# T set up from PSUM, a third plain projection tile, and a new tile order in a hybrid RWKV-7 / MLA / PEER block

### Which function is being tuned?

```
xn = RMSNorm(x)                       # 512 tokens, width 1024
p  = xn @ w_in                        # r, k, v (512 each), wd, ad (64 each), gd (160), q_down 384, kv_down 256, k_pe 32, gates 2 x 1024
p_mix = p_rw + rw_mu * (p_prev - p_rw)               # token shift of r, k, v, wd, ad, gd
w = -softplus(-(w0 + tanh(wd) @ w2)) - 0.5; decay = exp(-exp(w)); a = sigmoid(a0 + ad @ a2); g = sigmoid(gd) @ g2
kk = k * k_k / norm; k = k * (1 + (a - 1) * k_a)
step: sa = state @ -kk; state = state * decay + sa (kk * a)^T + v k^T; y = state @ r        # delta rule, 8 heads of 64
y_a = (groupnorm(y) + (r.k.r_k) v) * g @ rw_w_o
y_b = causal attention of 8 heads, q and k from low ranks, RMS-normed per head, with a shared rotary key, @ mla_w_o
h   = x + (sigmoid(gA) * y_a + sigmoid(gB) * y_b) @ w_out
out = h + PEER(RMSNorm(h))            # product keys, 8 heads x 16 experts of 16384 per token, rows gathered from HBM
```

### What was edited?

1. *Plain tile.* k1 joins `PLAIN` and is multiplied in fp32 after k0. The splits for gd0, gd1 and k2 are made ahead of the plain shifts.
2. *Order.* `TILES` ends v0 kpe v1 q0 v2 q1 v3 q2 instead of kpe q0 v0 q1 v1 q2 v2 v3, with what hangs on the names moved along.
3. *Spreading.* The scan goes from k3 to r0, kp_own from r2 to kv0, kk_rows to kv1, at, bt and kt to v1, v2 and q0, k_neg to kpe. The second lora products go ahead of k3. On ScalarE the sigmoids of gd go ahead of the first lora outputs, and the sines from r3 to ahead of Tanh.
4. *g product.* g2b and sg are padded with zeros to 128 rows (four memsets on GpSimd at its start).
5. *T from PSUM.* VectorE writes the level-1 part straight from PSUM, one half into `TmT`, the other into a new buffer `Mt`; adds the identity to both; and transposes both into `Tm`. ScalarE brings `Mt` across the partition halves into `TmT` (`side_home`). In the inverse as well, `turned_over` writes the second half to `Mt` and `side_home` brings it home.
6. *Levels.* GpSimd cuts level 2 of a group after the group's identity additions (`m_out`), then zeroes q_bd, then cuts level 4 of all groups, level 8 of all groups, and so on.
7. *MLA pieces.* `down_sums` stands on TensorE behind the first group's B products; qd is normed at g = 0, kvd at 1, kpe at 2, and kpe is rotated at 3.

```diff
-TILES = "wa k0 k1 gd0 gd1 k2 r0 k3 r1 kv0 r2 kv1 r3 kpe q0 v0 q1 v1 q2 v2 v3".split()
+TILES = "wa k0 k1 gd0 gd1 k2 r0 k3 r1 kv0 r2 kv1 r3 v0 kpe v1 q0 v2 q1 v3 q2".split()
-PLAIN = ["wa", "k0"]
+PLAIN = ["wa", "k0", "k1"]
+    Mt = [k.view(kb, [GP // 2, C]) for kb in (28, 54)]
...
             project_plain(1, range(2, KT))
+            project_plain(2, range(KT))
...
-                if name == "k3":
-                    pe.wait_ge(sw_ready, 2)
-                    pe.wait_ge(a_ready, 2)
-                    lora_pairs(2)
...
                     last.then_inc(g_done, 1)
+                    pe.wait_ge(sw_ready, 2)
+                    pe.wait_ge(a_ready, 2)
+                    lora_pairs(2)
...
-            down_sums()
             pe.wait_ge(kpe_out, 1)
...
+                if g == 0:
+                    down_sums()
                 pe.wait_ge(ak_out, 2 * g + 2)
...
-                (kv_columns, kpe_columns, kpe_swap, lambda: None)[g]()
+                (lambda: None, kv_columns, kpe_columns, kpe_swap)[g]()
...
-                pe.wait_ge(level_ready, g * len(A_level) + level + 1)
+                pe.wait_ge(level_ready, n + 1)
```

```diff
+            split_hi(NPL + 2)
+            act.wait_ge(ang_ready, 2)
+            for table, angle in ((k.sin, folded[0]), (k.cos, folded[1])):
+                for t in range(TT):
+                    last = act.activation(table[rope, t * P:(t + 1) * P], angle[QUARTER[t]], ACT.Sin)
+                last.then_inc(rope_ready, 1)
             act.wait_ge(mix_done, 1)
             act.activation(wa[0:64], wa[0:64], ACT.Tanh).then_inc(tw_ready, 1)
...
+            def side_home(src, g, count):
+
+                act.wait_ge(m_out, count)
+                for e in range(2):
+                    last = act.activation(sides(TmT, g, 1)[HALF[e]], src[HALF[1 - e]], ACT.Copy)
+                last.then_inc(tt_out, 1)
...
+                if g == 0:
+                    down_deviations()
+                side_home(Mt[0], g, g + 1)
                 act.wait_ge(KV_done, g + 1)
...
+                if 0 <= n - LAG - 1 < NX:
+                    m = n - LAG - 1
+                    side_home(Mt[m % 2], m % GR, GR + m + 1)
```

```diff
-                dve.transpose(flat(sides(dst, g, 0)), flat(sides(src, g, 0)))
-                for e in range(2):
-                    last = dve.transpose(flat(sides(dst, g, 1)[HALF[e]]), flat(sides(src, g, 1)[HALF[1 - e]]))
-                return last
+                dve.transpose(flat(dst[0]), flat(src[0]))
+                return dve.transpose(flat(dst[1]), flat(src[1]))
...
+                    level1 = level_mask("level1_t", slice(0, P), GP // 2)
+                    if half == 0:
+                        dve.tensor_tensor(sides(TmT, g, 0), unit_part(2, half, 1), level1, ALU.mult)
+                    else:
+                        dve.tensor_tensor(Mt[0], unit_part(2, half, 1), level1, ALU.mult)
                     dve.tensor_tensor(sides(AabT, g, half), unit_part(2, half, 1), level_mask("strict", slice(0, P), GP // 2), ALU.mult).then_inc(ab_out, 1)
...
-                link(dve.tensor_tensor(group(Tm, g), group(AabT, g), level_mask("level1_t", slice(0, P), GP), ALU.mult))
                 identity = fold.unsqueeze(1).to_broadcast([P, GP // 2, C])
-                dve.tensor_tensor(sides(TmT, g, 0), sides(Tm, g, 0), identity, ALU.add)
-                for e in range(2):
-                    last = dve.tensor_tensor(sides(TmT, g, 1)[HALF[e]], sides(Tm, g, 1)[HALF[1 - e]], identity[HALF[1 - e]], ALU.add)
-                last.then_inc(tt_out, 1)
-                dve.wait_ge(tt_out, g + 1)
-                turned_over(Tm, TmT, g).then_inc(t_out, 1)
+                dve.tensor_tensor(sides(TmT, g, 0), sides(TmT, g, 0), identity, ALU.add)
+                dve.tensor_tensor(Mt[0], Mt[0], identity, ALU.add).then_inc(m_out, 1)
+                dve.wait_ge(m_out, g + 1)
+                turned_over((sides(Tm, g, 0), sides(Tm, g, 1)), (sides(TmT, g, 0), Mt[0])).then_inc(t_out, 1)
...
-                if g == GR - 2:
+                if g == GR - 1:
 
                     dve.wait_ge(mla_pe, MLA_PE["kpe_swap"])
```

```diff
+            for rows in (slice(32, 64), HALF[1]):
+                pool.memset(g2b[rows], 0.0).then_inc(zero_ready, 1)
+                pool.memset(sg[rows, 1], 0.0).then_inc(zero_ready, 1)
...
-            for g in range(GR):
-                pool.wait_ge(ab_out, 2 * g + 2)
-                for level, dst in zip(LEVELS[1:], A_level):
+            for level, dst in zip(LEVELS[1:], A_level):
+                for g in range(GR):
+                    if dst is A_level[0]:
+                        pool.wait_ge(m_out, g + 1)
                     pool.tensor_tensor(group(dst, g), group(AabT, g), level_mask(f"level{level}_t", slice(0, P), GP), ALU.mult).then_inc(level_ready, 1)
-
-            pool.wait_ge(RV_done, GR)
-            pool.memset(q_bd[:, :], 0.0).then_inc(q_zero, 1)
+                if dst is A_level[0]:
+                    pool.wait_ge(RV_done, GR)
+                    pool.memset(q_bd[:, :], 0.0).then_inc(q_zero, 1)
```

More of the change, by code:

```diff
@@ L538, in _ @@
                     last.then_inc(kk2_done, 1)
-                if name == "kpe":
+                if name == "v0":
                     pe.wait_ge(inv_ready, 1)
@@ L621, in _ @@
                             pe.wait_ge(K_out if side is kt else B_out, 2 * g)
-                            if side is bt:
-                                pe.wait_ge(mla_dve, MLA_DVE[("kvd1", "kpe_normed", "kpe")[g - 1]])
+                            if side is bt and g >= 2:
+                                pe.wait_ge(mla_dve, MLA_DVE[("kvd1", "kpe_normed")[g - 2]])
                         elif side is bt:
@@ L946, in beside @@
                 if name == "k2":
+                    act.wait_ge(mix_done, S_AT["gd1"] + 1)
+                    act.activation(sg[:, 0], sg[:, 0], ACT.Sigmoid).then_inc(sg_ready, 1)
+                    act.activation(sg[0:32, 1], sg[0:32, 1], ACT.Sigmoid).then_inc(sg_ready, 1)
                     act.wait_ge(lo_ready, KT // 2)
@@ L949, in beside @@
                     lora_out(0)
[L950 to L953 removed]
+                if name == "r0":
+                    lora_out(2)
                 if name == "k3":
[L955 removed]
                     act.wait_ge(mix_done, S_AT["k3"] + 1)
@@ L973, in beside @@
                     act.activation(k.g[:, :, :], own_view(0), ACT.Copy).then_inc(g_out, 1)
-                if name == "v1":
+                if name == "q1":
                     act.wait_ge(kt_ready, 1)
-                    act.wait_ge(bt_ready, 1)
                     act.activation(down_sq[:, :], kvd[:, :], ACT.Square).then_inc(mla_act, 1)
+                    act.wait_ge(kpe_out, 1)
+                    act.activation(kpe_sq[rope], kpe[rope], ACT.Square).then_inc(mla_act, 1)
                 if name == "q2":
@@ L981, in beside @@
                     act.activation(q_down_sq[:, :], qd[:, :], ACT.Square).then_inc(mla_act, 1)
-                    act.activation(kpe_sq[rope], kpe[rope], ACT.Square).then_inc(mla_act, 1)
-                if name == "q0":
+                if name == "v1":
                     act.wait_ge(kpe_folded, 1)
                     act.activation(kpe[rope], ps[rope, 0], ACT.Copy, scale=1 / SCALE).then_inc(kpe_out, 1)
-                if name == "r3":
-                    act.wait_ge(ang_ready, 2)
-                    for table, angle in ((k.sin, folded[0]), (k.cos, folded[1])):
-                        for t in range(TT):
-                            last = act.activation(table[rope, t * P:(t + 1) * P], angle[QUARTER[t]], ACT.Sin)
-                        last.then_inc(rope_ready, 1)
             for n, name in enumerate(TILES):
@@ L1256, in _ @@
             dve.wait_ge(mix_done, len(shifted))
[L1257 removed]
+            dve.tensor_tensor(k.bonus[:, :, :], own_view(4), v[:, :, own], ALU.mult)
             dve.wait_ge(out_ready, NT - NPL)
@@ L1298, in _ @@
                     dve.wait_ge(mla_act, MLA_ACT["qd_sd"])
+                    dve.reciprocal(small[:, 40:48], small[:, 40:48]).then_inc(mla_dve, 1)
                     link(dve.reciprocal(q_down_rstd, q_down_rstd))
+                    for f in range(QT):
+                        dve.scalar_tensor_tensor(qd[:, f], qd[:, f], k.vec("mla_q_norm_w", f), q_down_rstd, ALU.mult, ALU.mult).then_inc(mla_dve, 1)
+                if g == 1:
                     dve.wait_ge(mla_pe, MLA_PE["kv_columns"])
@@ L1354, in _ @@
                     dve.wait_ge(t_out, GR + m + 1)
-                    turned_over(TmT, Tm, g).then_inc(tt_out, 1)
+                    if m >= 2:
+                        dve.wait_ge(tt_out, GR + m - 1)
+                    turned_over((sides(TmT, g, 0), Mt[m % 2]), (sides(Tm, g, 0), sides(Tm, g, 1))).then_inc(m_out, 1)
                 if m >= NX:
-                    dve.tensor_tensor(group(TmT, g), bank(2 + m % 2), group(TmT, g), ALU.add).then_inc(tt_out, 1)
+                    dve.wait_ge(tt_out, m + 1)
```

(1 more changed line is left out.)

92 lines of the change are left out of this document (47 added, 45 removed).

### Where does the old version spend its time?

How to read it: one execution, slowest core, us unless ns; L and a number is a source line. 1 busy time by engine, 2 the same in 40 slices (tenths; PEclk the granted TensorE clock), 3 DMA queues, 4 the chain that set the end, 5 groups by cost and what they waited for, 6 DMA issues and landing times. The chain is left out here.

```text
span 543.2 us, 9165 instructions; the slowest of 8 cores (535.4 to 543.2 us)
## 1 busy us (share of the span) xinstructions
PE 386.4 (71%) x3752; PEld 176.5 (32%) x3752; DVE 332.7 (61%) x690; ACT 132.8 (24%) x281; POOL 125.8 (23%) x121
## 2 busy tenths in 40 slices
PE   2967978899547997789998688406655666656655
PEld 1423433348535574663553343201100101011011
DVE  2694286963997569965553239779754444444443
ACT  3344298433123442111212012111100000000000
POOL 2730000000686000000000004624844434340000
PEclk9998789898797997568999988667955655555556
DMA  8733214404003543242269933999999999999994
GB/s 241 204 118 116 79 40 116 116 1 176 2 1 136 188 147 129 80 157 78 79 208 306 341 154 97 297 338 341 341 345 340 327 334 349 342 343 336 341 318 180
DMA packets 20346, 111.10 MB, mean 205 GB/s; under 512 B 2480, under 2 KB 2864, under 8 KB 10064
## 3 DMA queue, kind: packets, MB, share of 16 engines
q0 software_dynamic: 9504, 67.11, 36.6%
q1 hardware_dynamic: 10384, 43.17, 24.4%
q10 hardware_dynamic: 416, 0.23, 0.2%
HBM read 110.24 MB, written 0.26 MB: 203 GB/s over the span
## 5 line engine op out<-in xcount | busy, mean ns | idle before, releaser
L1595 PE MATMUL ps<-arena 128*64 128x512 f32 x256 | 110.6, 961 | 75.6 <-DVE arena L1708 75.0
L1735 POOL DMA_INDIRECT arena<-in_peer_uv_dram,arena x62 | 72.9, 1176 | 231.1 <-DVE arena L1689 156.2
L1715 DVE CUSTOM_DVE_ANT_0 arena<-arena 128x1024 f32<-128x1024 f32 x64 | 78.4, 1226 | 77.0 <-DMA arena<-in_peer_uv_dram,arena 76.8
L1595 PEld LDWEIGHTS ps<-arena 128*64 128x64 f32 x256 | 20.1, 190 | 167.0 <-issue 167.0
L449 PE MATMUL ps<-arena 128*128 128x512 f16 (+2 forms) x432 | 63.0, 307 | 13.8 <-DVE arena L1134 10.8
L1481 POOL TENSOR_TENSOR arena<-arena,consts 128x512 f32<-128x512 f32 x20 | 28.8, 1473 | 108.4 <-DVE arena L1283 108.4
L1634 ACT ACTIVATE arena<-arena 128x1 f32<-128x1 f32 x64 | 13.0, 203 | 159.4 <-DVE arena L1715 157.1
L449 PEld LDWEIGHTS ps<-arena 128*128 128x128 f16 (+1 forms) x432 | 29.5, 103 | 50.9 <-issue 20.1
L585 PE MATMUL ps<-arena 64*64 64x64 f32 x1152 | 28.0, 257 | 8.4 <-DVE arena L1353 6.7
L585 PEld LDWEIGHTS ps<-arena 64*64 64x64 f32 x1152 | 24.8, 167 | 19.2 <-issue 13.1
L1134 DVE SCALAR_TENSOR_TENSOR arena<-arena 128x1024 f16<-128x1024 f32 (+1 forms) x19 | 22.8, 1207 | 12.6 <-ACT arena L915 12.6
(11 more groups left out here) (306 smaller groups left out, 551.5 us busy)
## 6 DMA issues: line engine op xcount, KB each, us to landing
arena<-in_w_in_dram SPq DMA_DIRECT2D x19, 512.0 KB, 4.4
arena<-in_w_gate_dram SPq DMA_DIRECT2D x8, 1024.0 KB, 5.9
arena<-in_w_q_dram SPq DMA_DIRECT2D x8, 1024.0 KB, 16.9
arena<-in_w_out_dram SPq DMA_DIRECT2D x8, 512.0 KB, 5.6
arena<-in_xT_dram SPq DMA_DIRECT2D x8, 256.0 KB, 7.6
arena<-in_mla_w_o_dram SPq DMA_DIRECT2D x4, 512.0 KB
arena<-in_rw_w_o_dram SPq DMA_DIRECT2D x4, 512.0 KB
arena<-in_peer_uv_dram,arena POOLq DMA_INDIRECT x66, 43.8
```

Of the source, the lines that this page charges most:

```text
L1595: last = pe.matmul(ps[HALF[b], 5 + b], weights[:, j % 4], rows[s][:, D + b * T:D + (b + 1) * T], start=False, stop=j == PICKS - 1)
L1715: dve.tensor_tensor_reduce(junk, rows[s][:, 0:D], xrep, 1.0, 0.0, ALU.mult, ALU.add, dots[:, j:j + 1]).then_inc(dot_done, 1)
L1735: pool.indirect_dma_start(rows[s], None, io["peer_uv"], bass.IndirectOffsetOnAxis(ap=index[:, j:j + 1], axis=0)).then_inc(row_ld[s], 16)
```

### How long did it take before?

| | us |
|---|---|
| median of 3 runs (lowest, highest) | 547.43 (544.05, 550.55) |
| the profiled execution: its own time | 545.12 |
| its span, slowest core (5) | 543.2 |
| spans of all cores | 535.4 to 543.2 |
| PE, DVE, ACT, POOL busy on that core | 386.4, 332.7, 132.8, 125.8 |
| granted TensorE clock, mean | 0.772 of 2.4 GHz |
| HBM read by the core | 110.24 MB |

### Did it help?

New time over old: 0.9449, so faster.

The changed kernel takes 517.49 us (median), the kernel before 546.55 in the same runs: ratio 0.9449, 95% interval 0.9366 to 0.9532. The forecast was 523, with a range from 509 to 536. The profiled execution took 516.24 us, its span is 514.4, so 28.9 us are gone against the 545.1 of before. Executions in which the cores of one die ran longer at a lower granted clock are left out of the ratios and of all medians from here on: 526.27 us of the changed kernel here (without it the median is 516.24), and 528.22, 524.02 and 534.52 in e9, e10 and e11.

What follows compares the result with a forecast made beforehand. Projection bound mostly by TensorE, groups by VectorE, inverse by TensorE, VectorE, then TensorE; the 231 us after the trunk carried over. 545.1 - 10 - 18 + 8.3 - 2.5 = 523 us, range 509 to 536.

Steps and rivals of the forecast that it cites:

- Projection: Stage 29 to 125.4 us: 11.9 us of TensorE waits gone less 1.8 of added fp32 work, -10 us, between -5 and -14.
- Groups: Chunk-product set-up, 125.4 to 173.2 us: less VectorE work with T from PSUM, down_sums moved; together -18 us.
- the two bounds of the forecast for POOL's order: Groups: -11 us if the identity additions stay slow beside GpSimd, against the expected -18 with additions at 0.42 us.
- Transition: Groups to inverse: TensorE's second v_tile waits for the rotary key, now finished after group 3; +8.3 us contended, +4.3 uncontended.
- the rate of 4.8 ns an element: Transition: VectorE's cost beside GpSimd with two SBUF sources, making each of two rotary-key operations take 2.6 us.
- Inverse: Stage 173.2 to 243.6 us: one VectorE transpose fewer per step gains in about six steps, -2.5 us; later gate loads hidden.
- The smaller gain in the projection: Rival, 0.20: new order is DVE-bound earlier, -5 us there; with -15 in the groups the sum gives 531 us.
- the additions at 1.4: Rival, 0.05: the groups' identity additions stay at 1.4 us instead of 0.42, +8 us, 531 us.
- short tiles: Rival, 0.04: short tiles between make wide projection tiles run at 1.2 GHz, 10.2 instead of 5.3 us; all eight give 562.
- L1378 kept its 0.69 us: Rival, 0.05: GpSimd also slows VectorE products with a PSUM and an SBUF source in the inverse, +15 us, 538 us.
- The larger gain: Rival, 0.15: TensorE keeps its clock in the inverse, -8 us, and an uncontended rotary key gives -4 more: 511 us.
- The half after the trunk: From 312 us on, untouched by the change: 231 us carried over unchanged.

Runs made afterwards that it cites:

- e9: Changed kernel with VectorE's large products and the second lora pairs back at the tiles of before, tile order kept: 521.1 us (one run).
- e10: The changed kernel itself, run again beside two faster versions on one chip: median 517.38 us, ratio 0.9459.
- e11: Changed kernel with SyncE's gate loads 2 to 7 and the mask spread over later x_done counts, run again: median 510.29 us, ratio 0.9357.
- e3: Changed kernel with the tile k1 back in f16 pieces, tile order and spread products kept: 522.28 us, ratio 0.9563.
- e6: Changed kernel with down_sums back ahead of the groups on TensorE: 519.83 us (one run).
- e4: Changed kernel with GpSimd's level products back in the order of before, all five of a group once AabT is written: 514.26 us, ratio 0.9415.
- e5: Changed kernel with the two last operations on the rotary key each made in two halves of 256 elements: 520.78 us (one run).

### Why the forecast came out where it did

The time fell in the range, 5.5 us under the forecast, but two steps missed by 8 us and more, with opposite signs, so that the sum came as near as it did is in part luck.

*Projection, -10 forecast, -18.5 measured.* The waits were sized right in their sum, 7.5 us left and 7.4 found, though not by place: none stands ahead of the g product, where 1.0 had been kept, and a new one of 1.99 us at 44.19 waits for the plain shift of k1 (L1253). (The five last waits of before sum to 10.0 us, not to 9.1 as the forecast has it; it subtracts from the whole 19.4, so nothing hangs on that.) The term that failed is the other one, PE's own work, which was taken over unchanged (plus 1.8 us). It fell by 6.4 instead of rising by 1.8. The earlier trace rows had the 0.89 of the clock, and the forecast used the clock only in its rivals. e3 and e9 show the size: behind a wait of 3 to 5 us a wide tile takes 8.2 us instead of 5.3.

*Groups, -18 and -19.5.* The additions at 0.42 were right, and moving down_sums gave 2.8 us (e6) of the 3.5 forecast. But the two bounds of the forecast for POOL's order, -11 and -18, lay too far apart: the old order costs 2.6 us (e4), not 7.8, since in three of the four groups only the second addition meets a product of POOL, and in the first group none does. The forecast also took nothing off for the rotation that leaves the third group (2.1 us, 163.14 to 165.23), though it put the same operations on the transition. By subtraction some 12 us are left for T set up from PSUM, with fewer instructions and two additions where there had been three, and for shorter waits; no run undoes that part alone.

*Transition, +8.3 and +5.6.* The mechanism was right, the wait that replaces another is there (PE waits 1.73 us for L1339), but the size was off: 2.6 us were forecast for each of the two operations and 1.6 measured. The wrong term is the rate of 4.8 ns an element; what is to be added is a wait of about 0.95 us for each instruction that follows straight behind another (1.38 against 0.42 for 256 elements, 1.60 against 0.68 for 512), which e5 bears out.

*Inverse, -2.5 and +5.7.* The step that failed is the last sentence, that gate_load(2) to (7) may wait for POOL's last product because their pieces are needed 60 us later. That is true and was the wrong question: the loads were in nobody's way by their own lateness, but close together. Without them the stretch takes 49.5 us, 1.2 less than before, so of the expected 2.5 about half was there; the rest of the miss, 7 us, is the stop and the clock behind it.

*Rivals.* The smaller gain in the projection and the additions at 1.4 did not come; short tiles did not slow wide ones (5.34 us at 76.84). L1378 kept its 0.69 us beside POOL. The larger gain named a kept clock, in the inverse; it came in the projection. The half after the trunk was carried over rightly: from the addition that makes h to the end it is 233.2 us before and 232.3 after, by the mean of the cores.

### What carries over to other kernels?

Price a wait of TensorE by what it takes and by the slower clock behind it: take the busy time of a stage at the clock the row shows, and ask what it becomes when the waits go. When a load is delayed because nobody needs it yet, ask what queues behind it and whether they will leave together: keep large loads apart, also from the instructions. Read all cores of a trace for the odd one; one core of eight had shown the stop before.

### What did the runs show of the hardware?

TensorE can stop for 0.5 to 5.4 us in the middle of a run of matmuls, without a semaphore, where 1 MB loads keep the DMA engines busy (0.82 of 17.4 us). How close the loads must be is not settled: in the kernel before, core 2 stopped and core 5 did not, at a DMA share of 0.42 from 195 to 207 us on both. An operation of VectorE with two SBUF sources waits for the end of the running product of GpSimd: straight behind one another, operations of 256 and of 512 elements pay the same 0.95 us, and two halves pay twice. The wait goes by when the operation begins (0.2 us in the 0.89 of e4, 1.07 for its second addition), and the product beside it gets longer too (1.28 to 1.51 and 1.72).
